# Transposing x tiles and keys on TensorE, with a reordered start and a new end

### Which function is being tuned?

```python
def reference(x, norm_gain, w_in, lb_logits, conv_w, hgrn_norm_gain,
              conv_norm_gain, w_out, final_norm_gain):
    ...
        h = rmsnorm(x, norm_gain[l])
        proj = jnp.einsum('bsd,dc->bsc', h, w_in[l])
        q, f_logit, i_in, z_a, u, gate_b, gate_c, z_b = jnp.split(proj, splits, axis=-1)

        lb = lower_bounds[l]
        f = lb + (1.0 - lb) * jax.nn.sigmoid(f_logit.astype(jnp.float32))
        log_f = jnp.log(f)
        k = 1.0 - f
        ...
        o_a = hgrn2_chunkwise(q.reshape(hs), log_f.reshape(hs), k.reshape(hs), i_in.reshape(hs))
        ...
        o_a = o_a * jax.nn.silu(z_a)

        y_b = gate_b * causal_depthwise_conv(gate_c * u, conv_w[l])
        o_b = grouped_rmsnorm(y_b, conv_norm_gain[l], CONV_GROUPS) * jax.nn.silu(z_b)

        mixed = jnp.concatenate([o_a, o_b], axis=-1)
        x = x + jnp.einsum('bsc,cd->bsd', mixed, w_out[l])
    return rmsnorm(x, final_norm_gain)
```

### What does the change do?

Tiles 8 to 15 of x and the keys of blocks 1 to 3 are transposed by TensorE into PSUM, ScalarE copies the x tiles out and VectorE the keys; the DMA transposes go. The x tiles of block j+2 are transposed around the first output projections of block j, the keys of block j between the forget projections of block j+1 (those of the last block in block 2's output projection). At the start, tiles 1 to 3 of x are loaded on SyncE's queue behind tile 0, and the row of gains on ScalarE's; tile 0 is normalised in two halves with the gains read from PSUM; `warm` runs 4, 2 and 2 matmuls in place of 8, 8 and 4; the first group of values comes ahead of tile 4's transposes, and two squares of x come earlier. In the last block ScalarE's order of squares and reciprocal roots changes. At the end GpSimd no longer multiplies the last tile by the final gains but forms the means, and VectorE scales the last tile in two halves, straight from the sums.

```diff
                 else:
-                    sp.dma_start(out=out_d[t * 128:(t + 1) * 128, 0:512], in_=xa[0][:, 0:512]).then_inc(d_out[i], 16)
-
-            def transpose_x(t):
-
-                sp.wait_ge(v_xn, t + 1)
-                if t % 4 == 0:
-                    sp.wait_ge(ps.full, ps.get((GZB, t // 4 - 2, 3))[1])
-                i = t % 4
-                sp.dma_start_transpose(out=hT[t // 4 % 2][:, :, i * 128:(i + 1) * 128],
-                                       in_=xn_home(t)).then_inc(d_hT[i], 16)
-
-            def transpose_k(j, h):
-
-                if h == 0:
-                    sp.wait_ge(sx.full, sx.get(("u", j - 1, 3))[1])
-                sp.wait_ge(v_kinv, 4 * j + h + 1)
-                sp.dma_start_transpose(out=ktok[:, :, h * 128:(h + 1) * 128],
-                                       in_=kinv[:, h, :]).then_inc(d_kt[h], 16)
+                    sp.dma_start(out=out_d[t * 128:(t + 1) * 128, 0:512], in_=xout[i][:, 0:512]).then_inc(d_out[i], 16)

             load_x(0)
-            for hf in range(2):
-                sp.dma_start(out=(rso, rsc)[hf][0:1, :], in_=ng_d[:, hf * 512:(hf + 1) * 512]).then_inc(d_gbc, 16)
+            for t in range(1, 4):
+                load_x(t)
             sp.wait_ge(d_w[GU], 16)
...
                 load_xo(j, 2)
-                if j + 1 < NB:
-                    for h in range(4):
-                        transpose_k(j + 1, h)
                 load_xo(j, 0)
                 load_xo(j, 1)
-                if j + 2 < NB:
-                    for i in range(4):
-                        transpose_x(4 * j + 8 + i)
-                        if j == 0 and i >= 2:
-                            load_x(10 + i)
+                if j == 0:
+                    load_x(12)
+                    load_x(13)
                 load_xo(j, 3)
...

-            def first_keys(i):
-
-                bank, prev = tr.put(("k", 0, i))
+            def keys(j, i):
+
+                bank, prev = tr.put(("k", j, i))
                 if prev:
...
                 if i == 0:
-                    pe.wait_ge(v_kinv, 4)
+                    pe.wait_ge(v_kinv, 4 * j + 4)
                 for h in range(4):
...
                     pe.wait_ge(a_v, 4 * j + 4)
-                if j == 0:
-                    pe.wait_ge(v_kt, i + 1)
-                elif i == 0:
-                    for h in range(4):
-                        pe.wait_ge(d_kt[h], 16 * j)
+                pe.wait_ge(v_kt, 4 * j + i + 1)
                 for h in range(4):
...
             pe.wait_ge(v_ini, 3)
-            warm(8)
-            pe.wait_ge(d_gbc, 32)
+            warm(4)
+            pe.wait_ge(d_gbc, 16)
             pe.wait_ge(v_one, 1)
...
                 bank, _ = ps.put(("g", 0, hf))
-                pe.matmul(bank[:], Tst[0][0:1, 0:128], (rso, rsc)[hf][0:1, :], start=True,
+                pe.matmul(bank[:], Tst[0][0:1, 0:128], grow[:, hf * 512:(hf + 1) * 512], start=True,
                           stop=True).then_inc(ps.full, 1)
...
                 transposes(t)
-                warm((8, 4, 0)[t])
+                warm((2, 2, 0)[t])
             first_forget(0, 0)
...
             inproj(0, GF, 3)
+            first_values(0)
             transposes(4)
-            first_values(0)
+            first_values(1)
             transposes(5)
-            first_values(1)
             first_values(2)
...
                     inproj(j + 1, GF, i)
-                    if j == 0 and i:
-                        first_keys(i - 1)
-                if j == 0:
-                    first_keys(3)
+                    if i:
+                        keys(j, i - 1)
                 for i in range(4):
...
                     v_tile(j + 1, i)
+                    if i == 0:
+                        keys(j, 3)
                 update(j, 0)
...
                     inproj(j, GZB, c)
+                if j + 2 < NB:
+                    transposes(4 * j + 8)
+                    transposes(4 * j + 9)
                 first_outproj(j)
+                if j + 2 < NB:
+                    transposes(4 * j + 10)
                 for i in range(1, 4):
+                    if j + 2 == NB:
+                        keys(j + 1, i - 1)
                     outproj(j, i, 0)
+                    if j + 2 < NB and i == 1:
+                        transposes(4 * j + 11)
                     outproj(j, i, 1)
             j = NB - 1
+            keys(j, 3)
             inproj(j, GU, 0)
...

-            def mean_last(i, hf):
-
-                act.wait_ge(a_ssq2, 4 * (NB - 1) + 2 * i + hf + 1)
-                if hf:
-                    act.wait_ge(a_r2, 3 * i + hf)
-                sums = ss3[:, 2 * i + hf:2 * i + hf + 1]
-                act.activation(out=sums, in_=sums, func=AF.Identity, scale=1.0 / D,
-                               bias=ss3[:, 2 * i + hf - 1:2 * i + hf] if hf else epsb[:, 0:1]).then_inc(a_r2, 1)
-
             def rstd_last(i):
...
                 act.wait_ge(a_ssq2, 4 * (NB - 1) + 2 * i + n + 1)
-                act.wait_ge(a_r2, 3 * i + n)
+                act.wait_ge(p_mean, i + n)
                 act.activation(out=sums, in_=sums, func=AF.Ln, scale=1.0 / D,
                                bias=ss3[:, 2 * i + n - 1:2 * i + n]).then_inc(a_r2, 1)
-                act.wait_ge(a_r2, 3 * i + n + 1)
+                act.wait_ge(a_r2, 2 * i + 1)
                 act.activation(out=rstd2[:, NT - 4 + i:NT - 3 + i], in_=sums, func=AF.Exp,
...

+            act.dma_start(out=grow, in_=ng_d).then_inc(d_gbc, 16)
             act.dma_start(out=pp[:], in_=pp_d).then_inc(d_pp, 16)
...
             rstd_x(0)
-            bank, full = ps.get(("g", 0, 0))
-            act.wait_ge(ps.full, full)
+            square_x(1)
+            bank, _ = ps.get(("g", 0, 0))
+            act.wait_ge(v_x0, 1)
             act.copy(out=gbc[:, 0:512], in_=bank[:]).then_inc(a_g, 1)
-            square_x(1)
             rstd_x(1)
...
             rstd_x(3)
-            copy_hT(2)
+            copy_hT(0)
+            copy_hT(1)
             act.wait_ge(v_pd, 1)
...
             first_v(0)
+            square_x(6)
             first_v(1)
             exps(0, 0)
-            square_x(6)
+            square_x(7)
             first_v(2)
-            square_x(7)
             exps(0, 1)
...
                 if j + 2 < NB:
+                    copy_hT(4 * j + 8)
                     square_x(4 * j + 11)
+                    copy_hT(4 * j + 9)
                 square_out(4 * j)
+                if j + 2 < NB:
+                    copy_hT(4 * j + 10)
                 square_out(4 * j + 1)
+                if j + 2 < NB:
+                    copy_hT(4 * j + 11)
                 square_out(4 * j + 2)
...
             state(4 * j + 3)
+            rstd_c(j, 2)
             square_o(j, 3)
-            rstd_c(j, 2)
+            square_y(j, 3)
             rstd_o(j, 2)
-            square_y(j, 3)
             rstd_o(j, 3)
...
                 square_last(i, 0)
-                mean_last(i, 0)
                 square_last(i, 1)
                 if i == 3:
-                    mean_last(i, 1)
                     square_last(i, 2)
                 rstd_last(i)
+            act.wait_ge(v_fin, NT + 1)
             t = NT - 1
-            act.wait_ge(p_pre, 3)
-            act.wait_ge(a_r2, 13)
-            act.mul(out=xa[0][:, 512:D], in_=xa[0][:, 512:D], mul=rstd2[:, t:t + 1]).then_inc(a_fin, 1)
-            act.wait_ge(a_fin, 1)
-            act.dma_start(out=out_d[t * 128:(t + 1) * 128, 512:D], in_=xa[0][:, 512:D]).then_inc(d_out[3], 16)
+            act.dma_start(out=out_d[t * 128:(t + 1) * 128, 512:D], in_=xout[3][:, 512:D]).then_inc(d_out[3], 16)

...
                 elif t >= 12:
-                    dve.wait_ge(*hT_ready(t - 4))
+                    ring = x_ring(t - 4)
+                    dve.wait_ge(ring.full, ring.get(("x", (t - 4) // 4, t % 4))[1])
                 dve.scalar_tensor_tensor(out=xn_home(t), in0=x_tile(t), scalar=rstd[:, t:t + 1],
                                          in1=gbc[:], op0=ALU.mult, op1=ALU.mult).then_inc(v_xn, 1)
+
+            def first_normalise():
+
+                dve.wait_ge(*x_ready(0))
+                dve.wait_ge(a_rstd, 1)
+                for hf in range(2):
+                    bank, full = ps.get(("g", 0, hf))
+                    cs = slice(hf * 512, (hf + 1) * 512)
+                    dve.wait_ge(ps.full, full)
+                    ins = dve.scalar_tensor_tensor(out=xn_home(0)[:, cs], in0=x_tile(0)[:, cs], scalar=rstd[:, 0:1],
+                                                   in1=bank[:], op0=ALU.mult, op1=ALU.mult)
+                    ins.then_inc((v_x0, v_xn)[hf], 1)
+                dve.tensor_copy(out=gbc[:, 512:D], in_=bank[:]).then_inc(v_g, 1)

...

-            def first_k(i):
-                bank, full = tr.get(("k", 0, i))
+            def copy_k(j, i):
+                bank, full = tr.get(("k", j, i))
                 dve.wait_ge(tr.full, full)
...

-                dve.wait_ge(p_pre, 1)
```

(79 more changed lines are left out.)

### What did one profiled run look like?

How to read it: one execution, slowest core, us unless ns; L and a number is a source line. 1 busy time by engine, 2 the same in 40 slices (tenths; PEclk the granted TensorE clock), 3 DMA queues, 4 the chain that set the end, 5 groups by cost and what they waited for, 6 DMA issues and landing times.

```text
span 336.6 us, 6274 instructions; the slowest of 8 cores (333.3 to 336.6 us)
## 1 busy us (share of the span) xinstructions
PE 318.3 (95%) x1728; PEld 157.2 (47%) x1728; DVE 239.0 (71%) x409; ACT 215.8 (64%) x420; POOL 43.4 (13%) x97
## 2 busy tenths in 40 slices
PE   7697999999989999999999999999999999989992
PEld 2386544544434444544444444544444445543441
DVE  3636765889986647999876756889855569966364
ACT  4559967777865429886674437877564253778474
POOL 8432300000210124000020220000000120000004
PEclk9999999999999999999999999999999999997997
DMA  7999999999284884200614961000504330700114
GB/s 175 209 227 228 175 165 212 200 191 164 71 183 133 182 253 164 89 4 0 100 26 127 126 250 65 0 1 3 125 0 128 104 147 1 251 1 0 62 65 187
DMA packets 25093, 40.33 MB, mean 120 GB/s; under 512 B 16226, under 2 KB 16354, under 8 KB 24292
## 3 DMA queue, kind: packets, MB, share of 16 engines
q1 hardware_dynamic: 21028, 25.44, 26.4%
q0 software_dynamic: 3744, 14.22, 22.8%
q10 hardware_dynamic: 288, 0.28, 0.2%
HBM read 38.42 MB, written 8.39 MB: 139 GB/s over the span
## 4 chain that ended last, share of the span: by engine, by line
PE 82%; DVE 8%; issue 5%; ACT 2%; POOL 1%; POOLq 1%; DVEq 0%; ACTq 0%
PE ps L343 46%; PE ps L451 11%; PE ps L368 6%; PE ps L468 4%; PE sx L479 2%; DVE xn L940 2%; PE ps L358 2%; PE ps L322 1%; PE ps L487 1%; PE sx L393 1%; PE tr L443 1%; PE sx L410 1%; PE sx L436 1%; PE ob L343 1%; POOLq L1357 1%
## 5 line engine op out<-in xcount | busy, mean ns | idle before, releaser
L343 PE MATMUL ps<-hT,wg 128*128 128x512 bf16 x624 | 143.3, 380 | 0.4 <-ACT sa L783 0.2
L343 PEld LDWEIGHTS ps<-hT,wg 128*128 128x128 bf16 x624 | 59.7, 98 | 69.2 <-issue 3.5
L343 PE MATMUL ps<-hT,wp 128*128 128x512 bf16 x232 | 52.8, 379 | 0.0
L451 PE MATMUL ps<-wout,mixT 128*128 128x512 bf16 (+1 forms) x200 | 42.1, 370 | 0.0
L343 PEld LDWEIGHTS ps<-hT,wp 128*128 128x128 bf16 x232 | 22.4, 98 | 25.3
L451 PEld LDWEIGHTS ps<-wout,mixT 128*128 128x128 bf16 x200 | 19.6, 98 | 22.1
L783 ACT ACTIVATE sa<-ps 128x512 f32<-128x512 f32 x30 | 17.5, 597 | 15.7 <-PE ps L343 11.5
L368 PE MATMUL ps<-wp,hT 128*128 128x512 bf16 x96 | 22.7, 379 | 0.0
L726 ACT ACTIVATE Rbf<-Tst,dec 128x128 bf16<-128x128 f32 x60 | 19.0, 393 | 1.4 <-DVE Tst L1015 1.4
L1094 DVE TENSOR_TENSOR on<-ps,on 128x512 f32<-128x512 f32 x16 | 10.7, 688 | 11.2 <-PE ps L473 7.0
L1094 DVE TENSOR_TENSOR bb<-ps,bb 128x512 f32<-128x512 f32 (+1 forms) x17 | 11.1, 657 | 9.5 <-PE ps L451 5.9
(11 more groups left out here) (164 smaller groups left out, 517.1 us busy)
## 6 DMA issues: line engine op xcount, KB each, us to landing
wg<-w_g POOLq DMA_DIRECT2D x5, 1024.0 KB, 41.8
xa<-x SPq DMA_DIRECT2D x9, 512.0 KB, 4.2
bb<-x SPq DMA_DIRECT2D x8, 512.0 KB, 4.4
on<-x SPq DMA_DIRECT2D x8, 512.0 KB, 4.3
out<-on SPq DMA_DIRECT2D x8, 512.0 KB, 2.7
out<-bb SPq DMA_DIRECT2D x7, 512.0 KB, 2.6
wp<-w_p POOLq DMA_DIRECT2D x12, 256.0 KB, 18.5
wout<-w_out POOLq DMA_DIRECT2D x1, 2048.0 KB, 67.3
```

Of the source, the lines that this page charges most:

```text
L343: ins = pe.matmul(bank[:], w, hT[j % 2][:, k, :], start=(k == 0), stop=(k == 7))
L451: ins = pe.matmul(bank[:, 0:b - a], mixT[:, k, i * 128:(i + 1) * 128], wout[:, k, a:b], start=(n == 0), stop=(n == 7))
```

### What were the times without the change?

| | |
|---|---|
| time, median of 3 | 338.52 us |
| the profiled execution: time; span of its slowest core | 338.3 us; 336.6 us |
| spans of the 8 cores | 333.3 to 336.6 us |
| TensorE (PE) busy | 318.3 us, 95% of the span |
| VectorE (DVE), ScalarE (ACT), GpSimd (POOL) busy | 239.0, 215.8, 43.4 us |
| PE busy in 0-19, 19-37, 37-54 us | 14.23, 16.21, 15.61 us |
| PE busy in 62-98, 98-123, 301-326 us | 34.92, 24.79, 22.93 us |
| busy share of the DMA engines in 0-19, 19-37, 37-54 us | 0.90, 1.06, 1.01 |
| the chain that ended last, by engine | PE 82%, DVE 8%, issue 5%, ACT 2% |

### Faster or slower?

Run time went up by 1.3%.

The changed kernel takes 342.45 us (median of 4 runs, 341.9 to 342.94) against 338.46 us for the kernel before: a ratio of 1.0126, 95% interval 1.0101 to 1.0151. It is slower by 4.0 us.

A forecast was written before the change was run, and what follows sets the result against it. It took TensorE, busy 74.77 of 75 us mid-kernel, as the bound there, with gains only at both ends: 338.5 + 7.6 + 0.6 - 4.5 - 3.5 - 1.1 = 337.6 us, range 334 to 341.5 us.

The forecast's parts named there:

- The middle: From 123 to 198 us TensorE is busy 74.77 of 75 us; moved transposes of x and keys add 7.6 us.
- waits for late copies: Two late copies out of PSUM, by VectorE and ScalarE, may hold TensorE: 0.6 us.
- The start: Before the first scores: fewer warming matmuls, normalising from PSUM and earlier values bring them 4.5 us forward.
- The warming: At the start: eight warming matmuls take 3.41 us ahead of the second tile's transposes; fewer help bring scores forward.
- The bound on the start: No more than 4.5 us there: DMA engines busy throughout the first 54 us, values' weights landing at about 25 us.
- the keys' gain: The keys' copy gives back 0.7 us.
- The last block: Squaring y earlier removes TensorE's 2.1 us wait and the lost clock behind it: 3.5 us.
- the second half: Last block, behind the wait for squares of y: lost clock costs 0.8 us on eight matmuls, as much on the next.
- The end: At the kernel's end: the shorter end gives 0.4 us.
- The slower way: At the start: x tiles share DMA engines with weights, land no earlier; start gives back only 1.5 us: 340.6 us.

### Why was the prediction wrong?

The prediction was 337.6 us, a little faster; the kernel takes 342.45 us, slower by 4.0 us. The main cause is the one that it put first in its sum: the transposes that moved from the DMA engines to TensorE lengthen stages in which TensorE has no idle time. The old kernel with the transposes alone takes 342.2 us against 338.5; the new kernel with the transposes given back to the DMA takes 337.8 us. The rest of the change brings 3.5 us in the last block and loses most of it again at the start, where the prediction counted on another 4.5 us.

- **The middle.** Forecast: 7.6 us of transposes and 0.6 us of waits for late copies, less 0.7 us that TensorE had waited for the copies of block 0's keys (the price of the transposes, eight tiles at 0.61 us and twelve groups of keys at 0.22 us, adds up to 7.5). Measured on the median core: 6.2 us more between the first state updates of blocks 0 and 3, and 0.8 us won before them in the kernel with the transposes alone. The mechanism was right. The size between the two updates was 2.0 us too large because six of the eight tiles of x, those that TensorE reaches without a wait, take 0.45 us each and not 0.61 (1.0 us), and because block 0, from its first update to the end of its gates, became 1.2 us shorter (the waits came out 0.2 us larger). There the old chain ran through VectorE, with a normalisation of 1.28 us in it at 92.0 us; the new chain runs through TensorE alone. The 1.2 us come with the transposes and what was moved for them: the stretch took 47.5 us with the DMA transposes also under the new start, and 46.3 us with the transposes alone. That the moved normalisations did it is read from the two chains and was not tried. The waits, 0.8 us, were right in size but not in cause: TensorE awaits the normalisation of a block's fourth tile, which VectorE runs behind a residual, not a copy.
- **The start.** This is the step that failed. Fewer warming matmuls, the first tile normalised from PSUM and the values moved forward were to bring the first scores 4.5 us forward. The first state update came 2.1 us later, and 2.9 us later than in the kernel with the transposes alone: an error of 7.4 us in that term, which the middle's 2.0 us made up in part. The old start was read as a chain of work on TensorE that could be cut. It was a race of loads, and the change altered that race. With tiles 1 to 3 on SyncE's queue, beside the weights on GpSimd's, tile 3 was squared at 16.2 us in place of 13.4, and the constants that the transposes need landed 8.3 us after their issue in place of 3.7. Putting these loads back on GpSimd's queue brought 2.2 us. The Trainium skill, page "DMA: Bandwidth & Descriptors", section "Queues, rings and completion order", says that a DMA engine goes round-robin between the queues that it has work for; the later tiles agree with that, though no run here shows the order inside an engine. Near 40 us the late start costs once more: on every core TensorE waits 1.8 us for the normalisation of tile 6, where the old kernel waited at most 0.7.
- **The warming.** The old warming matmuls were counted as waste, 3.4 us ahead of the second tile. With fewer of them TensorE stood idle in pieces between the first transposes, and the first eight matmuls of the forget projections took 1.86 us in place of 1.04, the 1.2 GHz level in place of 2.4 (on the slowest core the granted clock is 0.50 from 20 to 24 us). With the loads on the old queue the kernel stood 1.8 us above the old one; the old warming counts besides brought it level (338.06 against 338.03 us). Moving the first two copies of transposed tiles from ScalarE, where they stand behind all its squares, back to VectorE instead brought it to 338.6 us, though the eight matmuls stayed slow. So the clock is one of two causes, and either repair is nearly enough.
- **The bound on the start** held: the weights of the values were to land at about 25 us, and in the two runs with a repaired start TensorE waits for them until 25.4 and 25.6 us (medians of the cores). These starts returned 1.2 to 1.4 us beyond the keys' gain, not 4.5: a bound on the values was set down, but the work behind them was still moved by the full sum. The rows were also read on the slowest core, where the old values began at 28.7 us; on the median core they began at 27.0 us, so that a bound of 25 us left them 2 us.
- **The last block.** Forecast 3.5 us (its terms, 2.1, 0.8 and 0.8, add up to 3.7); ScalarE's new order alone brought 3.5 us (335.06 against 338.53 us). The mechanism was right: with the squares of y made earlier TensorE's wait of 2.1 us for them is gone, and the eight matmuls behind it took 2.72 us on the slowest core and take 1.89. But the second half exists on six cores of eight only: the last block, up to its output projection, became 3.3 us shorter on those and 1.65 us on the other two. By the medians of the cores' times it is 3.0 us.
- **The end.** Forecast 0.4 us; not shown. From the last block's output projection to the end of the span the median core took 20.7 to 20.9 us in the three kernels with the old end and 20.6 to 20.8 us in the five with the new one.
- **The slower way.** It was named rightly, the x tiles sharing the DMA engines with the weights, but priced at a start that still gives back 1.5 us. In fact it gave back nothing and cost 2.9, against the kernel with the transposes alone.

On the median core, by the medians of the cores' times, the parts add up: 2.1 us at the start, 6.2 in the middle, -3.0 in the last block and -0.15 at the end make the 5.15 us measured. The span of the slowest core rose by less, 3.8 us: in the old kernel's profiled execution that core lay 2.05 us behind the median, in the new one's 0.7 us, and no run shows that the change brought this about.

### What carries over to other kernels?

Where one engine is busy through whole stages, work handed to it costs about its full length, and work that a DMA did there without a wait was free for it; put such a price first, and demand of the gains that are to pay for it a row each. In a start, ask of every load which other load it will now meet on the DMA engines, and of every filler matmul what clock the work behind it will have without it. A reordering that takes one wait off the path is worth timing by itself: the best kernel of this study, at 335.06 us, is the old one with only ScalarE's order in the last block changed.

### What did the runs show of the hardware?

A transpose of 128 by 128 bf16 on TensorE, at full clock, is recorded at 219 ns, but in a row the next one starts 56 ns later: four take up 0.22 us and eight 0.45 us, or 0.61 us behind a wait. The Trainium skill, page "TensorE: Matmul & The Clock Gate", section "Part 4: PE-mode transpose", gives about 275 ns for one in one kernel; this trace's 219 ns does not agree, and the 56 ns in a row are the number to price with here.

TensorE's rate at the start is told by its matmuls rather than by the granted clock in the windows: on the slowest core of the old kernel the clock stands at 1.00 from 12 to 16 us, while warming matmuls of 512 columns start 0.43 us apart, half the rate of the 0.22 us that they take later; on core 0 of the same execution the same spacing reads 0.50. On the slowest core of the changed kernel the column does show it, 0.50 from 20 to 24 us, right behind 3.1 us of idle TensorE.

The same wait does not cost the clock everywhere. Behind the wait of 2.07 us in the old kernel's last block the granted clock fell to 0.50 to 0.54 on six cores and stayed at 1.00 on two; in the kernel with the transposes alone, with the same wait, it fell on two cores and the other six kept their rate.
